# GpSimd takes the low part of five weight quarters in each mixer of a two-layer decoder trunk

## The chip, the cores and the metric

The kernel runs on one core of a Trainium2 chip. The metric is the device time of one execution in microseconds (us). The kernel before takes 1562.98 us, the median of 3 runs (1561.95 to 1563.1).

## The reference

Two layers; in each a mixer sub-layer and a channel sub-layer. The mixer makes one input projection whose columns feed four differential-attention heads and four mLSTM heads, joins them and projects back. The channel sub-layer is a dense SwiGLU in layer 0 and a top-2-of-8 expert SwiGLU in layer 1. The shift, scale and gate of every sub-layer come from the condition `c`.

```python
D_MODEL, SEQ, DEPTH = 1024, 256, 2
def reference(x, c, ...):
    c_act = silu(c)
    for i in range(DEPTH):
        sh1, sc1, g1, sh2, sc2, g2 = split(c_act @ ada_w[i] + ada_b[i], 6)
        h = rmsnorm(x, norm_g[i, 0]) * (1 + sc1) + sh1
        aq, ak, av, mq, mk, mv, mo, mi, mf = split(h @ w_in[i], IN_SPLITS)
        a_out = diff_attention(aq, ak, av, lam, lam_init, dist_bias, attn_norm_g[i])
        q, k = split(silu(causal_dwconv(concat(mq, mk), conv_w[i], conv_b[i])), 2)
        h_m = rmsnorm(sigmoid(mo) * mlstm_chunkwise(q, k, mv, mi + gate_b[i, 0], mf + gate_b[i, 1]))
        y = concat(a_out, h_m) @ w_out[i]
        x = x + g1 * rmsnorm(y, norm_g[i, 1])
        h = rmsnorm(x, norm_g[i, 2]) * (1 + sc2) + sh2
        y = swiglu(h, ...) if i % 2 == 0 else moe_swiglu(h, ...)
        x = x + g2 * rmsnorm(y, norm_g[i, 3])
```

All of it is float32, for 256 tokens.

## The kernel before

**Weights in two parts.** TensorE multiplies in a reduced float32 form (`fp32r`), so each weight quarter (128 x 1024 values, 512 KB) is split into a high and a low part, and each product is three matmuls (L1624 to L1626): high by high, high by low, low by high. A quarter goes through four hands. SyncE loads it into one of 14 `raw` buffers (L420). ScalarE copies it into `w_hi` with rounding (`hi_quarter`, L560). VectorE subtracts, `w_lo = raw - w_hi` (`lo_quarter`, L1001). TensorE multiplies with both. There are four `w_hi` and four `w_lo` buffers.

**One counter orders it.** `PLAN` lists all quarters of layer 0's mixer, the dense channel and layer 1's mixer in the order of loading. Each use of a `raw` buffer adds one to the semaphore `raw_used`: a low part, and also each tile of `ada_w`, which VectorE multiplies by `c` and sums (`ada_sum`, L1051 for a first tile and L1053 for a further one). TensorE waits for `raw_used` before it multiplies a quarter, and SyncE waits for it before it reloads the buffer 14 places on. So the counter must rise in the order of `PLAN`.

**The mixer.** Each of its seven input pieces (aq, ak, av, mq, mk, mv, mo, numbered 0 to 6) is 512 columns in four quarters, so there are 28 steps `s`; piece n, quarter q is step 4n + q. VectorE and ScalarE each have a loop over the 28 steps with the attention and mLSTM work placed by hand between the quarters. The places that matter here, on VectorE:

- in layer 0 an `ada_w` tile stands ahead of the quarter at each of steps 3 to 13, then at 15, 17, 19, 21, 23, 25
- step 9 copies the forget row (L1117); step 12 is the gate chain (L1122 to L1127), then a gate row (L1061, L1062)
- the maximum of scores (L1213) at steps 13, 16, 19, 22; the combination of two probability tables (`combine`, L1224 to L1232) at steps 15, 18, 21, 24
- the causal convolution's taps (L1093) at steps 20 to 22 for mq and 24 to 26 for mk

ScalarE exponentiates the scores (L750) before the high part of step 14, 17, 20, 23. TensorE transposes a head's probabilities (L1810) after steps 12, 15, 18, 21, and may start piece 5 (step 20) and piece 6 (step 24) only when the convolution of mq or mk has left the PSUM banks.

**GpSimd** only starts DMAs in the stretch of the mixers: gate rows, gate weights, and the stabiliser rows, which it stores to DRAM and loads back across all partitions (`stabilisers`, L501 and L503).

Of the kernel before, what the change touches and what calls it, by code (L numbers as in the profile page):

```python
# [28 lines left out]
ALU = mybir.AluOpType  # L29
# [7 lines left out]
L = 2  # L37
# [10 lines left out]
RAW = 14  # L48
MOE_RAW = 21
SPLIT = 4  # L50
# [46 lines left out]
def ada_beside(s):  # L97
    return [tile for tile, at in zip(ADA_BESIDE, ADA_AT) if at == s]
# [13 lines left out]
def late_quarters(t):  # L112
    return [(LATE_ADA[n // 8], n % 8) for n, at in enumerate(LATE_AFTER) if at == t]
# [10 lines left out]
def plan():  # L124

    for n in (0, 2):
        for k in range(8):
            yield ("ada", 0, n), k
    for l in range(L):
        for s in range(4 * len(W_IN)):  # L130
            if l == 0:
                for n, k in ada_beside(s):
                    yield ("ada", 0, n), k
            yield ("in", l, s // 4), s % 4
        for i, (n, q) in enumerate(OUT_FIRST + OUT_LAST):
            yield ("out", l, n), q
            if l == 0:
                for n, k in ada_beside(28 + i):
                    yield ("ada", 0, n), k
        if l == 0:  # L140
            for i in range(len(GROUPS)):
                for q in range(4):
                    yield ("ffn", 0, i), q
                    for piece, part in late_quarters(4 * i + q):
                        yield ("ada", *piece), part

PLAN = list(plan())
RAW_AT, SPLIT_AT = {}, {}
for _p, _q in PLAN:  # L150
    RAW_AT[_p, _q] = len(RAW_AT)
# [32 lines left out]
def trunk(nc, x, c, rel_bias, ada_w, ada_b, norm_g, w_in, gate_b, conv_w, conv_b, lam_vec, attn_norm_g,  # L184
          mlstm_norm_g, w_out, ffn_w1, ffn_w3, ffn_w2, router_w, moe_w1, moe_w3, moe_w2, tables, out):
    with ExitStack() as ctx:
# [5 lines left out]
        def sem(name):  # L192
            if name not in sems:
                sems[name] = ctx.enter_context(nc.semaphore(name))
            return sems[name]

        raw = sb("raw", [P, RAW, QW])
        w_hi = sb("w_hi", [P, SPLIT, QW], F32R)
        w_lo = sb("w_lo", [P, SPLIT, QW], F32R)  # L200
# [204 lines left out]
        def gw_load(eng, n):  # L405

            w = w_in[n].rearrange("(k p) n -> p k n", p=P)[:, :, GATE_COL:GATE_COL + 8] if n < L else \
                router_w[0].rearrange("(k p) n -> p k n", p=P)
            eng.dma_start(gw[:], w).then_inc(sem("gw_loaded"), 16)
# [5 lines left out]
        def _(sync):  # L415
            for r, (p, q) in enumerate(PLAN):
                if r >= RAW:
# [46 lines left out]
        @block.gpsimd  # L464
        def _(pool):

            pool.dma_start(lamc[0:N_BUCKETS, 4:4 + H], rel_bias).then_inc(sem("rel_loaded"), 16)
            gw_load(pool, 0)
            pool.dma_start(lamrow, lam_vec.rearrange("l f d -> (l f) d").partition_broadcast(P)
                           ).then_inc(sem("lam_loaded"), 16)  # L470
            pool.dma_start(gbias[:], gate_b.rearrange("l t h -> (t h) l"), allow_slow_non_contiguous=True
                           ).then_inc(sem("gbias_loaded"), 16)

            def gate_row_loads(l, sub, g, n):

                at = (2 + 3 * sub) * D
                pool.dma_start(grow[:, g, :], ada_b[l, at:at + D].partition_broadcast(P)
                               ).then_inc(sem(f"grow_loaded{2 * l + sub}"), 16)
                pool.dma_start(ngb[:, n, :], norm_g[l, 1 + 2 * sub, :].partition_broadcast(P)
                               ).then_inc(sem(f"grow_loaded{2 * l + sub}"), 16)  # L480

            pool.dma_start(tokens, tables[:, 1536:1538]).then_inc(sem("tokens_loaded"), 16)
            pool.wait_ge(sem("slots_zeroed"), 1)
            pool.dma_start(slot_list[0:NE * P, :].rearrange("(p e) o -> p (e o)", p=P), slot_tab).then_inc(sem("list_zeroed"), 16)

            pool.wait_ge(sem("bias_rows_copied"), 1)
            pool.dma_start(scratch[:, :, :].rearrange("h p n -> p h n"), brows).then_inc(sem("bias_stored"), 16)
            pool.wait_ge(sem("bias_stored"), 16)
            for h in range(H):
                skew = bass.AP(scratch, h * P * 384 + P - 1, [[383, P], [1, S]])  # L490
                pool.dma_start(biasT[:, h, :], skew).then_inc(sem("bias_loaded"), 16)

            pool.wait_ge(sem("ada_taken"), 4)
            gate_row_loads(0, 0, 0, 3)
            pool.wait_ge(sem("gw_split"), 1)
            gw_load(pool, 1)

            def stabilisers(l):

                pool.wait_ge(sem("gate_ready"), l + 1)  # L500
                pool.dma_start(stab_rows[l], grows[0:H, 3, :]).then_inc(sem("stab_stored"), 16)  # L501
                pool.wait_ge(sem("stab_stored"), 16 * (l + 1))
                pool.dma_start(decays[:, :, 0:S], stab_rows[l].partition_broadcast(P)).then_inc(sem("stab_loaded"), 16)  # L503

            stabilisers(0)
            pool.wait_ge(sem("x_added"), 2 * NT)
            pool.wait_ge(sem("ada_taken"), 7)
            gate_row_loads(0, 1, 1, 0)
            gate_row_loads(1, 0, 0, 1)
            gate_row_loads(1, 1, 2, 3)  # L510

            pool.wait_ge(sem("gw_split"), 2)
            gw_load(pool, 2)
            stabilisers(1)

            for i in range(NT):
                pool.wait_ge(sem("xn_ready"), 2 * (7 + i))
                pool.dma_start(xn_rows[i * P:(i + 1) * P, :], xn[:, i, :]).then_inc(sem("rows_stored"), 16)
            pool.wait_ge(sem("rows_stored"), 16 * NT)
            pool.wait_ge(sem("list_zeroed"), 16)  # L520
            pool.wait_ge(sem("places_ready"), 1)
            for j in range(4):
                pool.indirect_dma_start(slot_list[:, :], bass.IndirectOffsetOnAxis(ap=list_at[:, j:j + 1], axis=0),
                                        token_id[:, j % 2:j % 2 + 1], None).then_inc(sem("slots_listed"), 16)
            pool.wait_ge(sem("slots_listed"), 16 * 4)
            pool.dma_start(slot_tab, slot_list[0:NE * P, :].rearrange("(e p) o -> p (e o)", p=P),
                           allow_slow_non_contiguous=True).then_inc(sem("slots_loaded"), 16)
            pool.wait_ge(sem("slots_loaded"), 16)
            for e in range(1, NE):
                pool.wait_ge(sem("gathered"), 2 * e)  # L530
                pool.indirect_dma_start(xr, None, xn_rows[:, :], bass.IndirectOffsetOnAxis(ap=slot_tab[:, e:e + 1], axis=0)
                                        ).then_inc(sem("rows_fetched"), 16)
            pool.wait_ge(sem("gathered"), 2 * NE)
            pool.wait_ge(sem("ye_stored"), 16 * NE)
            for j, dst in enumerate((y_sb[:, 0, :], y_sb[:, 1, :], xr, ye_sb)):
                pool.indirect_dma_start(dst, None, ye_rows[:, :, :].rearrange("e p d -> (e p) d"),
                                        bass.IndirectOffsetOnAxis(ap=rows_at[:, j:j + 1], axis=0)
                                        ).then_inc(sem("rows_back"), 16)
# [450 lines left out]
        def _(dve):  # L989
# [8 lines left out]
            def lo_quarter(src, w, hi):  # L998

                dve.wait_ge(sem("hi_ready"), hi)  # L1000
                nc.vector.tensor_tensor(w_lo[:, w % SPLIT, :], src, w_hi[:, w % SPLIT, :],  # L1001
                                        ALU.subtract).then_inc(sem("raw_used"), 1)

            def plan_quarter(p, q):
                lo_quarter(raw[:, RAW_AT[p, q] % RAW, :], SPLIT_AT[p, q], SPLIT_AT[p, q] + 1)

            roots = [0]
# [36 lines left out]
            def ada_sum(l, n, k):  # L1044

                acc = part(LATE_PLACE[l, n] * NC, D) if (l, n) in LATE_ADA else ada_at[n]
                r = RAW_AT[("ada", l, n), k]
                dve.wait_ge(sem(f"raw_loaded{r % RAW}"), 16 * (r // RAW + 1))
                v = raw_slot(r, True)
                if k == 0:  # L1050
                    ins = nc.vector.tensor_scalar(acc, v, cact[:, k:k + 1], None, ALU.mult)  # L1051
                else:
                    ins = nc.vector.scalar_tensor_tensor(acc, v, cact[:, k:k + 1], acc, ALU.mult, ALU.add)  # L1053
                ins.then_inc(sem("raw_used"), 1)
                dve.wait_ge(sem("raw_used"), r + 1)
# [1116 lines left out]
```

## Time and profile before

| what | value |
|---|---|
| median of the runs | 1562.98 us |
| the profiled execution's own time | 1564.49 us |
| its span | 1562.7 us |
| TensorE matmuls busy | 1513.3 us, 97% of the span |
| VectorE busy | 1335.3 us, 85% |
| ScalarE busy | 1119.2 us, 72% |
| GpSimd busy | 35.6 us, 2%, 47 instructions |
| mean granted TensorE clock | 0.988 of full speed |

Busy shares are means over the whole span. The steps 3 to 27 of layer 0's mixer lie at 47 to 135 us of the span, those of layer 1 at 441 to 531 us; the change touches nothing else. In the rows below, PE is TensorE, DVE VectorE, ACT ScalarE, POOL GpSimd, SPq the DMA queue of SyncE. A matmul's duration in a row includes the time for its results to come out; the pace is the distance between starts.

### The profile page before, as it was taken

How to read it: one execution, taken by the hardware profiler on the slowest of the kernel's cores; microseconds unless marked ns; L12 is line 12 of the kernel's file. 1: busy time of each engine (PE TensorE's matmuls, PEld its weight loads, DVE VectorE, ACT ScalarE, POOL GpSimd, SP SyncE). 2: the span in 40 equal slices, each digit the busy share in tenths (PEclk: the TensorE clock that was granted, in tenths of full speed). 3: DMA queues.
4: the chain of work that ended last, by engine and by line, in shares of the span. 5: the costliest groups of instructions: out<-in, count | busy, mean ns of one | idle time of the engine just before them, and what ended most of it. 6: DMA issues, size and time to landing. Idle time of an engine off the chain costs nothing.

```text
span 1562.7 us, 22953 instructions
## 1 busy us (share of the span) xinstructions
PE 1513.3 (97%) x7335; PEld 1253.3 (80%) x7335; DVE 1335.3 (85%) x1510; ACT 1119.2 (72%) x1430; POOL 35.6 (2%) x47
## 2 busy tenths in 40 slices
PE   5989999999999988999999999999999999999997
PEld 3888788888788867888888888888888888888885
DVE  6898888787657768989989999989999999999997
ACT  2666644444456676888888888788788888888875
POOL 2000000000000001000000000000000000000100
PEclk9999999999989999999999999999999999999999
DMA  9976799999444538999999999999999999999990
GB/s 356 392 280 216 246 354 330 330 321 338 153 114 158 148 102 273 394 396 394 393 392 372 392 375 373 393 379 370 393 378 371 393 378 373 390 360 377 397 378 29
DMA packets 214308, 506.01 MB, mean 324 GB/s; under 512 B 16962, under 2 KB 17220, under 8 KB 214244
## 3 DMA queue, kind: packets, MB, share of 16 engines
q1 hardware_dynamic: 207072, 485.55, 85.5%
q0 software_dynamic: 4224, 13.75, 2.4%
q10 hardware_dynamic: 2948, 5.90, 1.0%
q8 instruction: 35, 0.57, 0.1%
q14 instruction: 29, 0.24, 0.0%
HBM read 498.05 MB, written 7.09 MB: 323 GB/s over the span
## 4 chain that ended last, share of the span: by engine, by line
PE 88%; DVE 6%; ACT 3%; issue 2%; DMA 1%; SPq 0%; ACTq 0%; DVEq 0%
PE PS L1624 27%; PE PS L1626 27%; PE PS L1625 27%; PE PS L1629 3%; PE PS L1956 2%; DVE w_lo L1001 2%; DMA raw<-in_ada_w 1%; ACT w_hi L560 1%; ACT area L649 1%; DVE grow L1053 1%; DVE area L1093 1%; PE PS L2061 0%; SPq L420 0%; ACT xn L610 0%; ACT area L750 0%
## 5 line engine op out<-in xcount | busy, mean ns | idle before, releaser
L1001 DVE TENSOR_TENSOR w_lo<-raw,w_hi 128x1024 fp32r<-128x1024 f32 x604 | 722.6, 1222 | 123.8 <-ACT w_hi L560 108.3
L560 ACT ACTIVATE w_hi<-raw 128x1024 fp32r<-128x1024 f32 x604 | 629.7, 1058 | 235.4 <-PE PS L1626 221.8
L1624 PE MATMUL PS<-w_hi,hT_hi 128*128 128x512 f32 x1280 | 505.2, 395 | 8.2 <-DVE area L1093 4.0
L1626 PE MATMUL PS<-w_hi,hT_lo 128*128 128x512 f32 x1280 | 499.7, 390 | 0.0
L1625 PE MATMUL PS<-w_lo,hT_hi 128*128 128x512 f32 x1280 | 499.4, 390 | 0.0
L1624 PEld LDWEIGHTS PS<-w_hi,hT_hi 128*128 128x128 f32 x1280 | 241.2, 188 | 60.7 <-DVE area L1093 4.6
L1001 DVE TENSOR_TENSOR w_lo<-area,w_hi 128x1024 fp32r<-128x1024 f32 x224 | 266.5, 1221 | 22.3 <-ACT w_hi L560 17.4
L1626 PEld LDWEIGHTS PS<-w_hi,hT_lo 128*128 128x128 f32 x1280 | 241.0, 188 | 50.8
L1625 PEld LDWEIGHTS PS<-w_lo,hT_hi 128*128 128x128 f32 x1280 | 241.3, 189 | 49.3 <-issue 0.7
L560 ACT ACTIVATE w_hi<-area 128x1024 fp32r<-128x1024 f32 x224 | 233.2, 1060 | 32.6 <-PE PS L1626 32.4
L1624 PE MATMUL PS<-w_hi,sT_hi 128*128 128x512 f32 x560 | 223.7, 399 | 2.1 <-DVE w_lo L1001 2.1
L1626 PE MATMUL PS<-w_hi,sT_lo 128*128 128x512 f32 x560 | 219.3, 392 | 0.0
L1625 PE MATMUL PS<-w_lo,sT_hi 128*128 128x512 f32 x560 | 218.3, 390 | 0.0
L1624 PEld LDWEIGHTS PS<-w_hi,sT_hi 128*128 128x128 f32 x560 | 105.6, 189 | 24.1 <-DVE w_lo L1001 4.2
L1626 PEld LDWEIGHTS PS<-w_hi,sT_lo 128*128 128x128 f32 x560 | 105.4, 188 | 22.9
L1625 PEld LDWEIGHTS PS<-w_lo,sT_hi 128*128 128x128 f32 x560 | 105.8, 189 | 20.3
L1053 DVE SCALAR_TENSOR_TENSOR area<-raw,cact,area 128x1024 f32<-128x1024 f32 x70 | 89.5, 1279 | 3.3 <-DMA raw<-in_ada_w 3.1
L838 ACT ACTIVATE sT_hi<-PS 128x512 fp32r<-128x512 f32 x70 | 41.2, 599 | 54.4 <-PE PS L1956 54.4
L1624 PE MATMUL PS<-hT_hi,w_hi 128*128 128x256 f32 x256 | 76.0, 297 | 1.2 <-DVE w_lo L1001 0.7
L1625 PE MATMUL PS<-hT_lo,w_hi 128*128 128x256 f32 x256 | 73.2, 286 | 0.0
L1626 PE MATMUL PS<-hT_hi,w_lo 128*128 128x256 f32 x256 | 73.2, 286 | 0.0
L833 ACT ACTIVATE area<-PS 128x512 f32<-128x512 f32 x70 | 41.2, 600 | 24.2 <-PE PS L1626 24.2
(236 smaller groups left out, 1027.6 us busy)
## 6 DMA issues: line engine op xcount, KB each, us to landing
raw<-in_moe_w SPq DMA_DIRECT2D x448, 512.0 KB, 6.2
area<-in_moe_w SPq DMA_DIRECT2D x224, 512.0 KB, 6.0
raw<-in_ada_w SPq DMA_DIRECT2D x96, 512.0 KB, 6.1
raw<-in_ffn_w SPq DMA_DIRECT2D x84, 512.0 KB, 5.2
raw<-in_w_in SPq DMA_DIRECT2D x56, 512.0 KB, 6.1
raw<-in_w_out SPq DMA_DIRECT2D x16, 512.0 KB, 3.7
ye_rows_dram<-area ACTq DMA_DIRECT2D x8, 512.0 KB, 6.7
grow<-in_ada_b POOLq DMA_DIRECT2D x4, 512.0 KB, 7.3
```

The source lines that it names most:

```text
L560: nc.scalar.activation(w_hi[:, w % SPLIT, :], src, ACT.Copy).then_inc(sem("hi_ready"), 1)
L649: ins = nc.scalar.activation(htmp[:, b % 2, j * S:(j + 1) * S], PS[:, banks[b], j * S:(j + 1) * S], ACT.Identity, bias=bias(k), scale=scal ...
L833: ins = nc.scalar.activation(hidden[:, b, :], PS[:, ps.gate_bank(b), :], ACT.Silu)
L838: ins = nc.scalar.activation(sT_hi[:, :, ps.turned_cols(ch, b)], PS[:, ps.turn_bank(b, ch), :].rearrange("p (a b) -> p a b", a=4), ACT.Copy)
L1001: nc.vector.tensor_tensor(w_lo[:, w % SPLIT, :], src, w_hi[:, w % SPLIT, :], ALU.subtract).then_inc(sem("raw_used"), 1)
L1053: ins = nc.vector.scalar_tensor_tensor(acc, v, cact[:, k:k + 1], acc, ALU.mult, ALU.add)
L1093: ins = nc.vector.scalar_tensor_tensor(qk[:, n, tap:S], psv[:, 0:S - tap], wt, qk[:, n, tap:S], ALU.mult, ALU.add)
L1624: nc.tensor.matmul(dst, a_hi, b_hi, start=start, stop=False, skip_group_check=True)
L1625: nc.tensor.matmul(dst, a_hi, b_lo, start=False, stop=False, skip_group_check=True)
L1626: return nc.tensor.matmul(dst, a_lo, b_hi, start=False, stop=stop, skip_group_check=True)
L1629: return nc.tensor.matmul(dst, a, b, start=start, stop=stop, skip_group_check=True)
L1956: ins = nc.tensor.transpose(PS[:, ps.turn_bank(b, c2), f * P:(f + 1) * P], hidden[:, b, f * P:(f + 1) * P], ident)
```

## The change

GpSimd computes `w_lo` of quarter 2 of pieces 1, 2, 4, 5 and 6 (steps 6, 10, 18, 22, 26) in both mixers, ten quarters in all. It waits for the high part and for every earlier use of a `raw` buffer, subtracts, and raises `raw_used`. VectorE leaves these quarters out, and its next use of a `raw` buffer (a low part or an `ada_w` tile) waits until `raw_used` shows GpSimd's.

```diff
+POOL_FIRST, POOL_LAST = (1, 2), (4, 5, 6)
+POOL_LO = {(("in", l, n), 2) for l in range(L) for n in POOL_FIRST + POOL_LAST}
...
+            def lo_quarters(l, pieces):
+                for n in pieces:
+                    r, w = RAW_AT[("in", l, n), 2], SPLIT_AT[("in", l, n), 2]
+                    pool.wait_ge(sem("hi_ready"), w + 1)
+                    pool.wait_ge(sem("raw_used"), r)
+                    nc.gpsimd.tensor_tensor(w_lo[:, w % SPLIT, :], raw[:, r % RAW, :], w_hi[:, w % SPLIT, :],
+                                            ALU.subtract).then_inc(sem("raw_used"), 1)
+
+            lo_quarters(0, POOL_FIRST)
             stabilisers(0)
+            lo_quarters(0, POOL_LAST)
...
             gw_load(pool, 2)
+            lo_quarters(1, POOL_FIRST)
             stabilisers(1)
+            lo_quarters(1, POOL_LAST)
...
+            def pool_lo_done(r):
+                if PLAN[r - 1] in POOL_LO:
+                    dve.wait_ge(sem("raw_used"), r)
+
             def plan_quarter(p, q):
+                if (p, q) in POOL_LO:
+                    return
+                pool_lo_done(RAW_AT[p, q])
                 lo_quarter(raw[:, RAW_AT[p, q] % RAW, :], SPLIT_AT[p, q], SPLIT_AT[p, q] + 1)
...
                 r = RAW_AT[("ada", l, n), k]
+                pool_lo_done(r)
                 dve.wait_ge(sem(f"raw_loaded{r % RAW}"), 16 * (r // RAW + 1))
```

The lines of the kernel after the change are higher by 17 at VectorE's low part (L1001 is L1018) and by 27 at the `ada_w` tiles (L1053 is L1080).

VectorE's queue in layer 0 before the change, from the `ada_w` tile of step 6 to that of step 8:

```order
L1053 SCALAR_TENSOR_TENSOR area<-raw,cact,area 128x1024 [waits raw_loaded11]
L1001 TENSOR_TENSOR w_lo<-raw,w_hi 128x1024 [waits hi_ready,raw_used]
L1053 SCALAR_TENSOR_TENSOR area<-raw,cact,area 128x1024 [waits raw_loaded13]
L1001 TENSOR_TENSOR w_lo<-raw,w_hi 128x1024 [waits hi_ready,raw_used]
L1111 MEMSET area 4x256 [waits gates_done]
L1112 TENSOR_SCALAR area<-PS,gbias 8x256 [waits dve_step]
L1053 SCALAR_TENSOR_TENSOR area<-raw,cact,area 128x1024 [waits raw_loaded1]
```

And after it, the same stretch:

```order
L1080 SCALAR_TENSOR_TENSOR area<-raw,cact,area 128x1024 [waits raw_loaded11]
L1080 SCALAR_TENSOR_TENSOR area<-raw,cact,area 128x1024 [waits raw_loaded13,raw_used]
L1018 TENSOR_TENSOR w_lo<-raw,w_hi 128x1024 [waits hi_ready,raw_used]
L1138 MEMSET area 4x256 [waits gates_done]
L1139 TENSOR_SCALAR area<-PS,gbias 8x256 [waits dve_step]
L1080 SCALAR_TENSOR_TENSOR area<-raw,cact,area 128x1024 [waits raw_loaded1]
```

The low part of step 6 is gone, and the two `ada_w` tiles that stood on its two sides now follow each other, the second with the new wait. Steps 10 and 11 of layer 0 read the same, with the L1078 tile second.

GpSimd's queue around the same place before the change, from the gate weights to the stabiliser rows and the gate rows behind them:

```order
L409 DMA gw<-in_w_in 128x8x8 [waits gw_split]
L501 DMA stab_rows_dram<-area 4x256 [waits gate_ready]
L503 DMA area<-stab_rows_dram 128x4x256 [waits stab_stored]
L477 DMA grow<-in_ada_b 128x1024 [waits ada_taken,x_added]
L479 DMA area<-in_norm_g 128x1024
```

And after it:

```order
L413 DMA gw<-in_w_in 128x8x8 [waits gw_split]
L515 ISA
L515 TENSOR_TENSOR w_lo<-raw,w_hi 128x1024 [waits raw_used,hi_ready] x2
L505 DMA stab_rows_dram<-area 4x256 [waits gate_ready]
L507 DMA area<-stab_rows_dram 128x4x256 [waits stab_stored]
L515 TENSOR_TENSOR w_lo<-raw,w_hi 128x1024 [waits raw_used,hi_ready] x3
L481 DMA grow<-in_ada_b 128x1024 [waits ada_taken,x_added]
L483 DMA area<-in_norm_g 128x1024
```

## Rows read from the trace of the kernel before

**Rows 1.** The page, parts 1 and 6 (KB each, us to landing).

```profile
PE 1513.3 (97%) x7335; PEld 1253.3 (80%) x7335; DVE 1335.3 (85%) x1510; ACT 1119.2 (72%) x1430; POOL 35.6 (2%) x47
...
grow<-in_ada_b POOLq DMA_DIRECT2D x4, 512.0 KB, 7.3
```

**Rows 2.** Chain that ended last, 56 to 135 us: start, us, what.

```profile
67.53 0.14 PE PS L1626
...
68.61 1.06 ACT w_hi L560
...
86.85 0.76 DVE area L1232 x2
...
113.77 1.56 DVE area L1093 x4
```

**Rows 3.** VectorE in time, layer 0: start, us, instruction, [idle before <-releaser].

```profile
54.33 1.28 DVE L1053 SCALAR_TENSOR_TENSOR area<-raw,cact,area 128x1024 f32<-128x1024 f32 x1
55.65 1.22 DVE L1001 TENSOR_TENSOR w_lo<-raw,w_hi 128x1024 fp32r<-128x1024 f32 x1
56.79 1.28 DVE L1053 SCALAR_TENSOR_TENSOR area<-raw,cact,area 128x1024 f32<-128x1024 f32 x1
...
65.24 1.28 DVE L1053 SCALAR_TENSOR_TENSOR area<-raw,cact,area 128x1024 f32<-128x1024 f32 x1
...
67.69 0.75 DVE L1051 TENSOR_SCALAR grow<-raw,cact 128x1024 f32<-128x1024 f32 x1
69.77 1.23 DVE L1001 TENSOR_TENSOR w_lo<-raw,w_hi 128x1024 fp32r<-128x1024 f32 x1 [1.33 <-ACT w_hi L560]
...
73.54 0.41 DVE L1127 TENSOR_TENSOR area<-area 4x256 f32<-4x256 f32 x1
...
95.80 0.75 DVE L1232 SCALAR_TENSOR_TENSOR area<-area,att 128x128 f32<-128x128 f32 x2
```

**Rows 4.** VectorE in time, layer 1.

```profile
517.33 1.23 DVE L1001 TENSOR_TENSOR w_lo<-raw,w_hi 128x1024 fp32r<-128x1024 f32 x1 [2.35 <-ACT w_hi L560]
```

**Rows 5.** ScalarE in time, layer 0.

```profile
52.69 1.06 ACT L560 ACTIVATE w_hi<-raw 128x1024 fp32r<-128x1024 f32 x1 [1.56 <-DMA raw<-in_w_in]
...
63.78 1.28 ACT L731 ACT_TABLE_LOAD   x1
...
68.61 1.05 ACT L560 ACTIVATE w_hi<-raw 128x1024 fp32r<-128x1024 f32 x1
```

**Rows 6.** GpSimd in time.

```profile
47.73 1.00 POOL L409 DMA_DIRECT2D gw<-in_w_in  x1 [8.95 <-DVE gw_lo L1103]
74.24 0.54 POOL L501 DMA_DIRECT2D stab_rows_dram<-area  x1 [25.51 <-DVE area L1127]
```

**Rows 7.** Tile raw, 40 to 130 us: from issue to landing.

```profile
DMA to landing us min/median/max: 3.4/12.1/16.1
```

**Rows 8.** TensorE in time, layer 0.

```profile
64.61 0.28 PE L1624 MATMUL PS<-hT_hi,w_hi 128*128 128x256 f32 x1
...
87.65 0.55 PE L1810 MATMUL PS<-K,area 128*128 128x128 f32 x3 [1.32 <-DVE area L1232]
...
98.38 0.49 PE L1810 MATMUL PS<-K,area 128*128 128x128 f32 x3
...
115.37 0.80 PE L1624 MATMUL PS<-w_hi,hT_hi 128*128 128x512 f32 x1 [2.13 <-DVE area L1093]
```

**Rows 9.** TensorE in time, layer 1.

```profile
513.90 0.50 PE L1624 MATMUL PS<-w_hi,hT_hi 128*128 128x512 f32 x1 [1.64 <-DVE area L1093]
...
527.28 0.50 PE L1624 MATMUL PS<-w_hi,hT_hi 128*128 128x512 f32 x1 [0.24 <-DVE area L1093]
```

**Rows 10.** Stretches: us, busy PE, PEld, DVE, ACT, POOL, then PEclk, DMA share, GB/s.

```profile
115.00:117.00 2.00, 1.63 (x4) 1.34 (x5) 2.00 (x3) 2.00 (x9) 0.00 (x0) 0.60 0.20 80
117.00:119.00 2.00, 2.00 (x7) 1.57 (x6) 1.27 (x2) 1.27 (x3) 0.00 (x0) 0.55 0.67 209
```

## The prediction

> **What bounds the kernel now.** I read part 1 of the page first: TensorE is busy 97% of the span and VectorE 85%, so a saving on VectorE is worth something only where TensorE waits for it [rows 1]. Next I read the chain of waits over layer 0's mixer. It shows TensorE alone up to 67.5 us. Then the chain leaves TensorE: the high part of step 11 on ScalarE at 68.6, VectorE from 69.8, and so on through the gate chain, the maximum of scores and the combination of the first head at 86.85, until TensorE transposes that head at 87.65. It leaves TensorE again at 98.6 and comes back after the convolution at 113.8 to 115.3 [rows 2]. In TensorE's own rows the same places are its waits: 1.32 us before 87.65 and 2.13 us before 115.37 in layer 0 [rows 8], 1.64 us before 513.90 and 0.24 us before 527.28 in layer 1 [rows 9]. Those four are what this change can shorten or lengthen.
>
> Then I read VectorE's rows around the five steps that move. At steps 6 and 10 of layer 0 it works without a pause: an `ada_w` tile, the low part, the next tile. The only slack until 87.65 that matters is the 1.33 us it waits at 69.77 for the high part of step 11 [rows 3]; that high part ran from 68.61 to 69.66 and hung on TensorE's work [rows 5]. So VectorE can fall back by 1.33 us there before the chain moves, and no more.
>
> **What is removed.** Ten low parts of 1.22 us leave VectorE, each worth 1.14 us of its queue, since the tile behind the one at 55.65 begins at 56.79 [rows 3]. What is late next, where it goes? At steps 18, 22 and 26 of layer 0 and all five of layer 1 the next quarter waits for ScalarE's high part or VectorE has slack; in layer 1 the quarter behind step 22 waited 2.35 us for it [rows 4], and the convolution that TensorE waits for at 115.37 and 513.90 stands ahead of the low part of step 22, not behind it. So the saving there is worth nothing. The same holds for 527.28: its convolution follows a VectorE queue that was started again by the 2.35 us wait, behind the quarter that went. I cost eight of ten places at 0, the cover being these waits. If the cover were gone, each could give back at most 1.14 us.
>
> **What is added at steps 6 and 10 of layer 0.** The tile of step 7 must now wait for GpSimd, and GpSimd may begin only when the tile of step 6 has been counted. There is nothing between the two on VectorE, so the whole of GpSimd's work lies on VectorE's path, where its own 1.14 us was. Queued behind the wait are the low part of step 7, the forget row, the gate chain, the scores: everything in the chain up to 87.65.
>
> The length of GpSimd's subtraction is in no row; GpSimd's rows are all DMA starts and four tiny fills. From below I bound it by VectorE's own 1.22 us [rows 3], from above by three times that, 3.7 us. I take twice, 2.44 us, near the VectorE row, because two operands of the same size must be read. (The Trainium skill, GPSIMD Engine Reference, section 3.1, gives 1.96 times VectorE's time for a two-input operation on 2048 columns; by it, an estimate would be 2.4 us, and the sum would be 0.2 us less. No row here shows it.) The handovers: ScalarE ended at 69.66 and VectorE began at 69.77, so 0.11 us into VectorE [rows 3, 5]; VectorE ended the gate chain at 73.95 and GpSimd began at 74.24, so 0.29 us into GpSimd [rows 3, 6].
>
> Step 6: the high part is ready at 53.75 [rows 5], the tile ends at 54.33 + 1.28 = 55.61. GpSimd 55.90 to 58.34, VectorE again at 58.45 instead of 56.79: +1.66. Step 10: the tile ends at 66.52, so VectorE begins the next one at 69.36 instead of 67.69: +1.67 [rows 3]. Together 3.33, less the 1.33 of slack, 2.0 us later at the gate chain. Nothing from there to 87.65 absorbs it, so TensorE's wait grows from 1.32 to 3.3 us. The quarters themselves are no problem: TensorE begins step 7 at 64.61 [rows 8], and its low part is ready by 61.
>
> After 87.65 TensorE is continuous up to 98.4, where it transposes the second head without a wait [rows 8], and the second departure of the chain starts from ScalarE's first tap, which waits for TensorE. So the 2.0 us are carried to the end whole.
>
> **The library.** The instruction ahead of GpSimd's first subtraction has no wait, so it starts when the gate weights are issued, at 47.73 + 1.00 = 48.73 [rows 6]. GpSimd is needed at 55.90, so 7.2 us of it are hidden. No row shows such a load. From below it is as ScalarE's table load, 1.28 us [rows 5]; from above the longest landing of a weight quarter in this crowded stretch, 16.1 us [rows 7]. The nearest row by kind is a transfer issued from GpSimd's own queue, 7.3 us from issue to landing for 512 KB [rows 1]. I take 7.3, so 0.1 us is exposed. Were it 12.1, the median landing of a weight quarter here [rows 7], it would be 4.9. The Trainium skill, GPSIMD Engine Reference, section 2.1, says a first call to freshly loaded code pays about 6 us; by it the exposed part would be 0, and the sum 0.1 us less.
>
> **The clock.** After the wait of 2.13 us before 115.37 the granted clock was 0.60 in the next 2 us and 0.55 in the 2 us after [rows 10], that is its lower level of 1.2 GHz for most of it; after the waits of 1.32 and 1.64 us it stayed at full. The lost time was 2 x 0.40 + 2 x 0.45 = 1.7 us. A wait of 3.3 us is longer than the one that brought this, so I expect the clock to fall once more behind 87.65: +1.7 us, all on TensorE's path.
>
> **Sum.** 2.0 + 0.1 + 1.7 = 3.8 us. The profiled execution took 1564.49 us, so its like would take 1568.3. The runs shown have a median of 1562.98, 1.5 lower; on them the sum gives 1566.8 us.
>
> **Rivals.**
>
> *Not slower than can be told (0.2%, 3.1 us): the wait grows but the clock holds, or GpSimd is quick.* With the clock at full speed the sum is 2.1 us, 1565.1. For it: the clock held after waits of 1.32 and 1.64 us, and only one wait of each size is seen. Against: 3.3 us is half as long again as the 2.13 that lowered it. The delay also falls with GpSimd's time, two for one: delay = 2 x (T + 0.40 - 1.14) - 1.33, which is 0 at T = 1.4 us. At T under 1.4, and with the slow stretch behind 115.37 gone because all of it has moved in time, the kernel would be faster by 1.7 us, 1561.3. It decides from T = 1.4, close to VectorE's own time, so it is unlikely, and even then it is within 0.2%.
>
> *The library load is long.* Every us beyond 7.2 adds one at step 6, and TensorE feels it at 87.65 in the same way. At 12.1 us the delay is 2.0 + 4.9 = 6.9, with the clock 8.6, so 1571.6; at 16.1 us, 1575.6. For it: the DMA queues are crowded at 47 to 60 us (landings of 12.1 us in the median). Against: GpSimd's transfers are not in SyncE's queue.
>
> *GpSimd and VectorE get in each other's way.* At steps 22 and 26 GpSimd works while VectorE does the maximum of scores and the last taps, which is the very work TensorE waits for at 115.37, 513.90 and 527.28 and nearly so in layer 0's step 24. If VectorE were held for GpSimd's whole 2.44 us at each of these four, that is 9.8 more, 1576.6. No row shows the two together. The Trainium skill, SBUF — State Buffer, section "Who interferes with whom", says that a VectorE instruction with two SBUF inputs, or in a two-port mode, blocks against a GpSimd one that reads SBUF, and that one with a single SBUF input does not. The scores and the taps read PSUM and one SBUF tile, so by this rule these four places cost 0. What it would hold is the combination of the second head at step 18, whose last row is at 95.80 for 0.75 us [rows 3]. That is 1.8 us before TensorE needs it at 98.38 [rows 8], and TensorE will come 3.7 us later; so it is hidden too.
>
> **Chances.** The forecast, a longer wait with a lower clock and little or nothing of the load exposed: 0.40, own range 1565.8 to 1568.5. The clock holds, or GpSimd is quick: 0.31, 1562.5 to 1566. A long library load: 0.19, 1569 to 1576. Interference: 0.08, 1570 to 1577. Something that gains over 3.1 us: 0.02. The range is 1563.6 to 1573. Slower by over 0.2% gets nearly all of the first, third and fourth: 0.60. Within 0.2%: 0.37. Faster: 0.03.
>
> **What would show it.** Right: GpSimd rows of about 2.4 us at step 6 and 10, VectorE's tiles of steps 7 and 11 waiting for them about 1.6 us beyond the old distance; TensorE's wait before the first head's transposes about 3.3 us and, behind it, a stretch at the lower clock; the waits before piece 5 and 6 as they were. Wrong: a GpSimd row under 1.4 us, or VectorE waiting at step 7 well beyond 2.8 us (the load), or VectorE's L1093 and L1213 counterparts longer than before, or a wait before piece 5 that has shrunk, which would mean that the chain to it was VectorE's after all.

## The result: slower by 0.4%

| | median of 7 runs, us | lowest to highest |
|---|---|---|
| before | 1563.10 | 1561.7 to 1565.1 |
| after | 1568.61 | 1566.94 to 1572.92 |

The ratio is 1.0038 with a 95% interval of 1.0026 to 1.0051, that is 5.9 us (4.1 to 8.0) more. Here and below a difference in us is worked out from the ratio and its interval, which need not be the difference of the two medians (5.5 us here). The profiled execution of the kernel after took 1566.94 us, the quickest of its seven, with a span of 1565.1.

The page of the kernel after, parts 1 and 5 (the group of VectorE's low parts):

```profile
PE 1513.3 (97%) x7335; PEld 1255.2 (80%) x7335; DVE 1327.1 (85%) x1500; ACT 1118.9 (71%) x1430; POOL 62.3 (4%) x57
...
L1018 DVE TENSOR_TENSOR w_lo<-raw,w_hi 128x1024 fp32r<-128x1024 f32 x594 | 710.1, 1222 | 128.2 <-ACT w_hi L577 112.9
```

Against [rows 1] the shares hardly move: GpSimd has 26.7 us more, VectorE 8.2 less (ten low parts fewer would be 12.2), TensorE's work is the same; 3.1 of the 4.0 us between the two are three multiplications that were held, two of them below and one of 0.83 us instead of 0.17 at step 19 of layer 1. Nothing here shows a loss; it has to be read at the waits. GpSimd's rows in time, the two of layer 0 ahead of the stabilisers and step 22 of both layers:

```profile
55.64 2.41 POOL L515 TENSOR_TENSOR w_lo<-raw,w_hi 128x1024 fp32r<-128x1024 f32 x1 [7.05 <-DVE area L1080]
68.02 2.40 POOL L515 TENSOR_TENSOR w_lo<-raw,w_hi 128x1024 fp32r<-128x1024 f32 x1 [9.98 <-DVE area L1080]
...
115.64 2.35 POOL L515 TENSOR_TENSOR w_lo<-raw,w_hi 128x1024 fp32r<-128x1024 f32 x1 [15.04 <-DVE w_lo L1018]
...
513.65 2.37 POOL L515 TENSOR_TENSOR w_lo<-raw,w_hi 128x1024 fp32r<-128x1024 f32 x1 [13.71 <-ACT w_hi L577]
```

One subtraction takes 2.35 to 2.41 us in all ten places. VectorE around those places (start, us, instruction, idle time before it and what ended it):

```profile
54.21 1.28 DVE L1080 SCALAR_TENSOR_TENSOR area<-raw,cact,area 128x1024 f32<-128x1024 f32 x1
58.14 1.28 DVE L1080 SCALAR_TENSOR_TENSOR area<-raw,cact,area 128x1024 f32<-128x1024 f32 x1 [2.65 <-POOL w_lo L515]
...
66.59 1.28 DVE L1080 SCALAR_TENSOR_TENSOR area<-raw,cact,area 128x1024 f32<-128x1024 f32 x1
70.51 0.75 DVE L1078 TENSOR_SCALAR grow<-raw,cact 128x1024 f32<-128x1024 f32 x1 [2.64 <-POOL w_lo L515]
...
114.28 1.21 DVE L1018 TENSOR_TENSOR w_lo<-raw,w_hi 128x1024 fp32r<-128x1024 f32 x1
...
116.63 1.38 DVE L1244 TENSOR_SCALAR att<-att 128x4 f32<-128x4 f32 x1
117.93 1.63 DVE L1120 SCALAR_TENSOR_TENSOR area<-PS,colT,area 128x253 f32<-128x253 f32 x4
...
514.64 1.40 DVE L1244 TENSOR_SCALAR att<-att 128x4 f32<-128x4 f32 x1
```

Two things stand there. At steps 7 and 11 VectorE waits 2.65 and 2.64 us for GpSimd. (It waits for it in the same way, 2.33 us, at the tile of step 19, behind step 18; TensorE does not come to feel that one.) And the multiplication of the four score maxima by -1 (L1244, 128x4 values) takes 1.38 and 1.40 us at step 22. It takes 0.17 us in the kernel before and at the other places where GpSimd does nothing beside it. It ends as GpSimd's subtraction ends, and the third tap (L1120), for which TensorE waits, starts behind it. TensorE's waits:

```profile
61.51 0.59 PE L1656 MATMUL PS<-area,K 8*4 8x256 f32 x2 [0.46 <-DVE area L1139]
...
89.18 0.90 PE L1837 MATMUL PS<-K,area 128*128 128x128 f32 x3 [2.45 <-DVE area L1259]
...
112.86 0.55 PE L1837 MATMUL PS<-K,area 128*128 128x128 f32 x3 [0.59 <-DVE area L1259]
...
119.62 0.57 PE L1651 MATMUL PS<-w_hi,hT_hi 128*128 128x512 f32 x1 [3.34 <-DVE area L1120]
...
517.64 0.50 PE L1651 MATMUL PS<-w_hi,hT_hi 128*128 128x512 f32 x1 [2.86 <-DVE area L1120]
```

Against [rows 8, 9]: before the first head 2.45 instead of 1.32 us, plus a new wait of 0.46 at 61.51; before piece 5 3.34 instead of 2.13 us in layer 0, and 2.86 instead of 1.64 in layer 1. And behind the first head the clock is low, where it was full before. The stretches (us, busy PE, PEld, DVE, ACT, POOL, then granted clock, DMA share, GB/s):

```profile
89.00:91.00 2.00, 1.82 (x9) 1.82 (x10) 2.00 (x9) 0.49 (x1) 0.00 (x0) 0.55 1.03 391
91.00:93.00 2.00, 2.00 (x13) 2.00 (x13) 1.97 (x7) 1.39 (x7) 0.00 (x0) 0.60 1.02 380
```

At piece 5 the kernel after is 4.25 us behind in layer 0 (119.62 against 115.37) and 3.74 us in layer 1 (517.64 against 513.90), though layer 1 adds 1.2 of its own. Some of the loss came back between the layers in this one execution, where the clock happened to be kinder: granted 1.00 and 0.54 at 410 to 430 and 430 to 445 us, against 0.81 and 0.68 before, which is 1.7 us less lost. That closes the sum at layer 1: 4.25 - 1.7 + 1.2 is 3.75. The rest of the way to the 2.4 us by which the spans differ I have not followed. Single executions of one kernel differ by 3 to 6 us here, so the medians decide on the time and the profiles on the waits.

### The profile page after: what moved, and what is told of

It reads as the page before. It is cut to its first block, busy times and chain, and to the rows that moved or that the text cites. A ratio compares the mean times of both kernels' runs of the same rounds, so it can differ in the third digit from the quotient of the medians.

```text
span 1565.1 us, 22971 instructions
## 1 busy us (share of the span) xinstructions
PE 1513.3 (97%) x7335; PEld 1255.2 (80%) x7335; DVE 1327.1 (85%) x1500; ACT 1118.9 (71%) x1430; POOL 62.3 (4%) x57
## 4 chain that ended last, share of the span: by engine, by line
PE 86%; DVE 6%; ACT 2%; issue 1%; POOL 0%; ACTq 0%; DVEq 0%; POOLq 0%
PE PS L1651 27%; PE PS L1653 27%; PE PS L1652 27%; PE PS L1656 3%; PE PS L1983 2%; DVE w_lo L1018 1%; DVE grow L1080 1%; DVE area L1120 0%; PE PS L2088 0%; ACT xn L627 0%; ACT w_hi L577 0%; ACT area L767 0%; ACT area L666 0%; DVE area L1170 0%; PE PS L1682 0%
## 5 line engine op out<-in xcount | busy, mean ns | idle before, releaser
L1018 DVE TENSOR_TENSOR w_lo<-raw,w_hi 128x1024 fp32r<-128x1024 f32 x594 | 710.1, 1222 | 128.2 <-ACT w_hi L577 112.9
L1018 DVE TENSOR_TENSOR w_lo<-area,w_hi 128x1024 fp32r<-128x1024 f32 x224 | 266.4, 1221 | 22.3 <-ACT w_hi L577 17.4
L1080 DVE SCALAR_TENSOR_TENSOR area<-raw,cact,area 128x1024 f32<-128x1024 f32 x70 | 89.5, 1279 | 6.0 <-DMA raw<-in_ada_w 3.0
```

## Theories

**Two places.** The loss comes from (1) steps 6 and 10 of layer 0, where GpSimd's time lies whole on VectorE's path, with the lower clock behind the longer wait in some executions, and (2) step 22 of both layers, where GpSimd holds up the negation. The other six places cost nothing. **Rivals:** each of the ten handovers costs a little, about 0.55 us; or all of it comes from steps 6 and 10 and the clock.

## Experiments: one part of the change at a time

**Steps 6 and 10 of layer 0 alone.** In this and the other runs that change `POOL_LO`, GpSimd's loop goes over the quarters that it names; that part of the edit is left out here.

```diff
-POOL_LO = {(("in", l, n), 2) for l in range(L) for n in POOL_FIRST + POOL_LAST}
+POOL_LO = {(("in", 0, n), 2) for n in POOL_FIRST}
```

> GpSimd takes only steps 6 and 10 of layer 0's mixer. Theory (the change costs by two mechanisms: GpSimd's 2.4 us lie whole on VectorE's path at these two steps, and at step 22 of both layers GpSimd holds up VectorE's negation of the score maxima): the first mechanism alone, 1.5 us of delay at the first head's transposes and 0 to 1.7 us by the clock that may fall behind that longer wait, so 1.5 to 3.3 us over before. The wait before piece 5 stays as before, 2.1 and 1.6 us. Rival (the loss is spread over all ten handovers, about 0.55 us each): 1.1 us over before. Rival (all of the 5.5 us come from these two steps, through the lower clock): 5 us or more.

Measured: 1566.76 us, median of 11, against 1564.11 of before, run beside it; ratio 1.0013 (1.0004 to 1.0022), 2.0 us (0.6 to 3.4). TensorE's waits:

```profile
89.88 0.55 PE L1837 MATMUL PS<-K,area 128*128 128x128 f32 x3 [2.45 <-DVE area L1259]
...
112.05 0.55 PE L1837 MATMUL PS<-K,area 128*128 128x128 f32 x3 [0.60 <-DVE area L1259]
...
117.60 0.50 PE L1651 MATMUL PS<-w_hi,hT_hi 128*128 128x512 f32 x1 [2.14 <-DVE area L1120]
...
513.24 0.50 PE L1651 MATMUL PS<-w_hi,hT_hi 128*128 128x512 f32 x1 [1.64 <-DVE area L1120]
```

The wait before the first head is the 2.45 us of the kernel after, and those before piece 5 are 2.14 and 1.64, as before the change. So at these waits this part does what it was said to, and no more. In this execution the clock did not fall behind the 2.45 us: from one head to the third (89.88 to 112.05) it is 22.17 us, as before the change (87.65 to 109.82), where the kernel after has 23.68 (89.18 to 112.86). The lower clock costs 1.5 us there when it comes. The profiled execution, 1563.79 us, is also no middle one: it is one of three of the eleven at 1563.1 to 1563.9 us, with a mean granted clock of 0.990 or 0.991, while the other eight lie at 1566.0 to 1568.3 us with 0.988 or 0.989.

**Step 22 alone, in both layers.**

```diff
+POOL_LO = {(("in", l, 5), 2) for l in range(L)}
```

> GpSimd takes only step 22 in both mixers. Theory: the negation (128x4) takes 1.4 instead of 0.17 us in both layers and TensorE's wait before piece 5 grows by 1.2 us each, so 2.4 us over before, more where the clock falls behind the longer wait in layer 1. Rival (all of the loss at steps 6 and 10): 0. Rival (0.55 us for each handover): 1.1 us.

Measured: 1567.71 us, median of 12, against 1564.11; ratio 1.0019 (1.0011 to 1.0028), 3.0 us (1.7 to 4.4). VectorE's negation and TensorE's waits:

```profile
114.36 1.39 DVE L1244 TENSOR_SCALAR att<-att 128x4 f32<-128x4 f32 x1
...
117.35 0.80 PE L1651 MATMUL PS<-w_hi,hT_hi 128*128 128x512 f32 x1 [3.36 <-DVE area L1120]
...
514.38 1.40 DVE L1244 TENSOR_SCALAR att<-att 128x4 f32<-128x4 f32 x1
...
517.38 0.50 PE L1651 MATMUL PS<-w_hi,hT_hi 128*128 128x512 f32 x1 [2.87 <-DVE area L1120]
```

The negation takes 1.39 and 1.40 us and the waits before piece 5 grow to 3.36 and 2.87. The rival that knows only steps 6 and 10 falls, and the interval (1.7 to 4.4) leaves out the 1.1 us of the rival with ten equal handovers. Behind the 3.36 us the granted clock was 0.56, 0.50, 0.50 and 0.73 in the four stretches of 2 us from 116 to 124 us, a loss of 3.4 us where before lost 1.7, so this part too can cost something through the clock.

**The other six places.**

```diff
+POOL_LO = {(("in", l, n), 2) for l in range(L) for n in POOL_FIRST + POOL_LAST if n != 5 and (l or n > 2)}
```

> GpSimd takes steps 18 and 26 of layer 0 and 6, 10, 18 and 26 of layer 1, the six places where neither mechanism of the theory is at work. Theory: within 0.5 us of before. Rival (0.55 us for each of ten handovers): 3.3 us over before. TensorE's waits of over 0.5 us should be those of before.

Measured: 1564.09 us, median of 11, against 1564.11; ratio 0.9995 (0.9986 to 1.0004), 0.8 us less (2.2 less to 0.6 more). VectorE's scaling in the combination of the second head at step 18 of layer 0, its negation at step 19 of layer 1, and TensorE's waits:

```profile
96.71 2.70 DVE L1256 TENSOR_SCALAR area<-area,att 128x128 f32<-128x128 f32 x2
...
100.24 0.55 PE L1837 MATMUL PS<-K,area 128*128 128x128 f32 x3 [0.22 <-DVE area L1259]
...
116.86 0.50 PE L1651 MATMUL PS<-w_hi,hT_hi 128*128 128x512 f32 x1 [2.15 <-DVE area L1120]
...
130.60 0.50 PE L1651 MATMUL PS<-w_hi,hT_hi 128*128 128x512 f32 x1 [0.79 <-DVE area L1120]
...
497.53 0.84 DVE L1244 TENSOR_SCALAR att<-att 128x4 f32<-128x4 f32 x1
...
514.83 0.50 PE L1651 MATMUL PS<-w_hi,hT_hi 128*128 128x512 f32 x1 [1.65 <-DVE area L1120]
```

No handover shows a cost: before the first head (1.32 us in this trace, at 89.14) and before piece 5 in both layers TensorE's waits are those of before, and the time is too. The 0.84 us row shows that the negation is held at step 19 of layer 1 too, by the subtraction of step 18; there it hides, for ScalarE comes later anyway. The first row shows a third such case, a larger one: the scaling of the second head's table, also a multiplication from SBUF to SBUF, takes 2.70 us beside the subtraction of step 18 (96.67 to 99.07) instead of 0.55. It brings TensorE a new wait of 0.22 us before the second head, which the wait before the third head gives back: from the first head to the third it is 22.17 us as before. The wait of 0.79 us before piece 6 is not the change's: the run with steps 6 and 10 alone and the one with the reduction form have it too (0.81 and 0.82), and what the three share against before is that the clock held behind piece 5. The three parts measured apart give 2.0 + 3.0 - 0.8 = 4.2 us, just inside the interval of the whole (4.1 to 8.0).

**The kernel after, with the negation in another form.**

```diff
-                nc.vector.tensor_scalar(att[:, h, 0:4], att[:, h, 0:4], -1.0, None, ALU.mult
+                nc.vector.tensor_reduce(att[:, h, 0:4], att[:, h, 0:4].unsqueeze(2), AX, ALU.max, negate=True
```

> The kernel after the change, with the negation of the four score maxima done by a reduction over one element with a negated result instead of a multiplication by -1; the same values, the same place, the same waits. Theory (the multiplication is held while GpSimd works since it wants the path that GpSimd has, not because of its place): its row stays near 0.2 us at step 22, TensorE's wait before piece 5 goes back to 2.1 and 1.6 us, and the time is 2.4 us under the kernel after the change, about 3 us over before. Rival (any VectorE instruction at that place is held until GpSimd is done, or it is the handover of its result that is late): its row is 1.4 us again and nothing changes against the kernel after.

Measured: 1567.01 us, median of 11, against 1564.11; ratio 1.0017 (1.0008 to 1.0026), 2.7 us (1.3 to 4.1) over before, where the kernel after had 5.9. GpSimd's subtraction of step 22, VectorE's new form and its third tap beside it, and TensorE's waits before the first head and piece 5:

```profile
91.92 0.55 PE L1837 MATMUL PS<-K,area 128*128 128x128 f32 x3 [2.43 <-DVE area L1259]
...
118.37 2.36 POOL L515 TENSOR_TENSOR w_lo<-raw,w_hi 128x1024 fp32r<-128x1024 f32 x1 [15.05 <-DVE w_lo L1018]
...
119.36 0.16 DVE L1244 TENSOR_REDUCE att<-att 128x4 f32<-128x4 f32 x1
119.44 1.64 DVE L1120 SCALAR_TENSOR_TENSOR area<-PS,colT,area 128x253 f32<-128x253 f32 x4
...
121.13 0.50 PE L1651 MATMUL PS<-w_hi,hT_hi 128*128 128x512 f32 x1 [2.13 <-DVE area L1120]
...
516.74 0.50 PE L1651 MATMUL PS<-w_hi,hT_hi 128*128 128x512 f32 x1 [1.65 <-DVE area L1120]
```

The reduction runs from 119.36 in 0.16 us, in the middle of GpSimd's 118.37 to 120.73. So it was held for its form, not for its place or by the handover. The waits before piece 5 are 2.13 and 1.65 us again, and what is left of the loss is part (1). The Trainium skill, SBUF — State Buffer, section "Who interferes with whom", names both: a `tensor_scalar` from SBUF to SBUF can enter a two-port mode and then blocks against GpSimd, and `tensor_reduce` never does on trn2. These rows agree, with 1.38 against 0.16 us; and with what it says beside, that an operation with one SBUF input is free, for the score maxima and the taps beside GpSimd keep their lengths (the third tap takes 1.64 us here, most of it in GpSimd's time, as it did before the change).

## Experiments on the clock and the library

**Filler ahead of the first head.** Matmuls without use, in layer 0 alone (the text below says each layer; the edit reached only layer 0), into the bank that the transposes overwrite.

```diff
+                if n == 0:
+                    pe.wait_ge(sem("ada_taken"), 6)
+                    keep_busy(8, PROBS_BANK)
                 pe.wait_ge(sem("probs_ready"), n + 1)
```

> The kernel after the change, with 8 matmuls of 512 columns without use put on TensorE ahead of its wait for the first head's probabilities in each layer, into the bank that the transposes overwrite. In layer 0 they fill some 1.8 of the 2.45 us of that wait. Theory (part of the loss is the lower clock that falls behind this wait in some executions): no stretch at the lower clock begins at 86 to 93 us, the transposes start when they did, and the median is up to 1.5 us under the kernel after, less if few executions had it. In layer 1 TensorE did not wait there, so the filler costs up to 1.8 us of its own unless a later wait absorbs it; the wait before piece 5 (2.9 us) takes it up. Rival (the clock does not hang on this wait): a slow stretch starts there as before and the time is the same or longer.

Measured: 1571.84 us, median of 5, against 1564.02; ratio 1.0048 (1.0034 to 1.0062). The filler was sized wrongly: it is full float32, and 8 of them are 16 records of 7.03 us together, so the transposes came at 94.24 instead of about 90:

```profile
87.38 7.03 PE L1656 MATMUL PS<-K 128*128 128x512 f32 x16
94.24 0.49 PE L1840 MATMUL PS<-K,area 128*128 128x128 f32 x3
```

That is a failed experiment: it says only what one such matmul costs, 0.86 us. With 2 of them:

> The kernel after the change with 2 idle-time matmuls of 512 columns ahead of the wait for the first head's probabilities, in layer 0 alone. The run with 8 of them showed that one takes 0.86 us there, so two fill 1.7 of the 2.45 us. Theory (part of the loss is the lower clock behind this wait): the transposes start when they do in the kernel after, no stretch at the lower clock begins at 86 to 93 us, and the median is 0 to 1.5 us under the kernel after, that is 4 to 5.5 us over before. Rival (the filler itself costs, by the time it takes to end): 0.5 us or more over the kernel after.

TensorE's filler and the transposes behind it:

```profile
88.11 1.88 PE L1656 MATMUL PS<-K 128*128 128x512 f32 x4
90.74 0.55 PE L1840 MATMUL PS<-K,area 128*128 128x128 f32 x3 [0.75 <-DVE area L1259]
```

The wait is down to 0.75 us and no slow stretch begins at 86 to 93 us. The median is 1568.53 us of 12 runs against 1564.07, ratio 1.0025 (1.0016 to 1.0034), 3.9 us over before. That is 2.0 us under the kernel after, where the theory allowed up to 1.5, but the intervals overlap: what the clock adds to the median is not settled by this. What the profiles show before the first head: behind a wait of 2.43 to 2.45 us (kernel after, steps 6 and 10 alone, reduction form) the clock fell in two of three; behind 1.30 to 1.32 us (before, step 22 alone, the other six, step 4 and step 21 below) in none of five. Before piece 5 of layer 0 it is less orderly: behind 3.34 to 3.36 us it fell in all four profiles that have it; behind 2.13 to 2.15 us in two of five (before and step 4 alone); behind the 2.96 us of a run below it held at 1.00, and behind the 1.82 us of another it fell to 0.65 and 0.50. In layer 1 it fell behind 2.86 or 2.87 us in one of four (the run with 8 fillers). So a longer wait had the lower clock behind it more often, but its length alone does not decide.

**The library load.** GpSimd takes one quarter only, step 4 of layer 0: `POOL_LO = {(("in", 0, 1), 0)}`.

> GpSimd takes one quarter only, step 4 of layer 0. Its inputs are ready at about 50.9 us, 2.2 us after the instruction that names the program library can start (48.7), where step 6 left it 7.2 us. Theory (the load takes some microseconds, all hidden at step 6): GpSimd's row starts later than 51.0, and the start less 48.7 is the load's time, 3 to 7 us. Rival (nothing is loaded, the library is there): it starts at 51.0.

One execution was measured. GpSimd's start of the gate weights, VectorE's tile of step 4, and GpSimd's subtraction:

```profile
49.03 1.00 POOL L413 DMA_DIRECT2D gw<-in_w_in  x1 [8.95 <-DVE gw_lo L1130]
...
50.73 1.28 DVE L1080 SCALAR_TENSOR_TENSOR area<-raw,cact,area 128x1024 f32<-128x1024 f32 x1
...
52.17 2.40 POOL L515 TENSOR_TENSOR w_lo<-raw,w_hi 128x1024 fp32r<-128x1024 f32 x1 [2.13 <-DVE area L1080]
```

All is 1.3 us later in this execution. The tile of step 4 ends at 52.01 and GpSimd begins at 52.17, as fast as it answers at any other step, 2.1 us after the last DMA start ends (50.03). So whatever the instruction that names the library does behind that start takes under 2.2 us here, and the load of 3 to 7 us that I expected does not show. The Trainium skill (GPSIMD Engine Reference, section 2.1) has about 6 us for the first call to freshly loaded code; this measurement, of one execution, shows no such time, and it decides here.

## Experiments that look for a gain

If a low part is worth taking off VectorE only where it stands ahead of something that TensorE waits for, then step 21 is the place, ahead of the third tap in both layers; and in layer 0 the `ada_w` tiles ahead of the two combinations are as good a thing to move, with no second engine.

**Step 21 on GpSimd, with the reduction form.** `POOL_LO = {(("in", l, 5), 1) for l in range(L)}`.

> GpSimd takes only step 21 of both mixers, whose low part stands on VectorE between the second tap and the score maxima, ahead of the third tap that TensorE waits for; the negation is the reduction form. Theory (a low part is worth taking where it stands in the chain ahead of a wait of TensorE, with other VectorE work beside it): TensorE's wait before piece 5 shrinks by 1.1 us in each layer, to 1.0 and 0.5, and the time is 2 us under before; a lower clock behind layer 0's wait goes with it. Rival (the handover between VectorE and GpSimd costs as much as it gives): no difference.

Measured: 1564.94 us, median of 11, against 1564.02; ratio 1.0008 (0.9999 to 1.0017). TensorE's waits, and VectorE's wait for ScalarE at step 23 of both layers:

```profile
114.56 0.50 PE L1651 MATMUL PS<-w_hi,hT_hi 128*128 128x512 f32 x1 [0.99 <-DVE area L1120]
...
118.70 1.23 DVE L1018 TENSOR_TENSOR w_lo<-raw,w_hi 128x1024 fp32r<-128x1024 f32 x1 [1.87 <-ACT w_hi L577]
...
121.71 0.55 PE L1837 MATMUL PS<-K,area 128*128 128x128 f32 x3 [0.70 <-DVE area L1259]
...
129.44 0.50 PE L1651 MATMUL PS<-w_hi,hT_hi 128*128 128x512 f32 x1 [1.04 <-DVE area L1120]
...
514.16 0.50 PE L1651 MATMUL PS<-w_hi,hT_hi 128*128 128x512 f32 x1 [0.50 <-DVE area L1120]
...
518.73 1.23 DVE L1018 TENSOR_TENSOR w_lo<-raw,w_hi 128x1024 fp32r<-128x1024 f32 x1 [3.49 <-ACT w_hi L577]
...
521.73 0.55 PE L1837 MATMUL PS<-K,area 128*128 128x128 f32 x3 [1.12 <-DVE area L1259]
```

The waits before piece 5 shrink to 0.99 and 0.50 us, as expected. But others stand behind them: 0.70 us before the last head and 1.04 before piece 6 in layer 0, 1.12 before the last head in layer 1. (Of the 1.04 some 0.8 is no loss to this edit, as the profiles above with the clock held have 0.79 to 0.82 there.) At step 23 VectorE waits 1.87 and 3.49 us for ScalarE's high part, behind the last head's exponentials, and the last combination stands behind that: ScalarE's chain had not moved, and TensorE, earlier by 1.1 us, met it. The expectation missed this; most of the gain was given back one wait later.

**The tiles behind the combinations, nothing on GpSimd.**

```diff
-                        for tile in ada_beside(s):
-                            ada_sum(0, *tile)
+                        if s not in (15, 21):
+                            for tile in ada_beside(s):
+                                ada_sum(0, *tile)
...
+                    if l == 0 and s in (15, 21):
+                        for tile in ada_beside(s):
+                            ada_sum(0, *tile)
```

> The kernel before, with nothing on GpSimd; at steps 15 and 21 of layer 0 the ada_w tile (1.28 us) stands behind the combination of the head's probabilities instead of ahead of it. Theory (VectorE's order sets TensorE's waits of 1.32 and 0.61 us before the transposes): both go to nearly 0 and the time is 1.3 to 1.9 us under before, unless the wait before piece 5 grows by what was won at the second place, in which case 1.3. Rival (TensorE's wait there is set by ScalarE's exponentials): no difference.

Measured: 1563.59 us, median of 11, against 1564.02; ratio 0.9994 (0.9985 to 1.0003), 0.9 us less (2.3 less to 0.5 more). TensorE's one wait in layer 0's stretch:

```profile
114.51 0.50 PE L1628 MATMUL PS<-w_hi,hT_hi 128*128 128x512 f32 x1 [2.96 <-DVE area L1093]
```

The waits before the first and third head are gone, and that before piece 5 is 2.96 us instead of 2.13. Of the 1.93 us won at the two heads 0.83 come back there, which leaves 1.1 us; the interval holds that and 0. The clock held behind the 2.96 us, and there is no wait before piece 6.

**Both together.**

> Step 21 on GpSimd in both layers, the reduction form, and the two tiles behind the combinations. Theory: the gains of the two add, about 3.5 us under before, 1560.5 us. Rival: they share one wait in layer 0, so about 2.5 us.

Measured: 1561.10 us, median of 11, against 1564.02; ratio 0.9981 (0.9972 to 0.9990), 3.0 us less (1.6 to 4.4). TensorE's waits:

```profile
113.98 0.50 PE L1655 MATMUL PS<-w_hi,hT_hi 128*128 128x512 f32 x1 [1.82 <-DVE area L1120]
...
510.04 0.50 PE L1655 MATMUL PS<-w_hi,hT_hi 128*128 128x512 f32 x1 [0.50 <-DVE area L1120]
...
517.62 0.55 PE L1841 MATMUL PS<-K,area 128*128 128x128 f32 x3 [1.13 <-DVE area L1259]
```

Layer 0 now has one wait in this stretch, 1.82 us, where before had three, 4.06 together: 2.2 us less, within the interval of the gain. Layer 1 has 0.50 + 1.13 where it had 1.64, so nothing was won there. It is nearer to the rival's 2.5 us than to the 3.5 of the sum, but the interval holds both. This kernel beats both, before and after; it is the one with the interval wholly under 1.

## Why the prediction came out near and yet short

It said 1566.8 us, with 1563.6 to 1573.0 as range and 0.60 for slower; measured were 1568.61. Its sum was 3.8 us, the measured difference 5.9 (4.1 to 8.0), so the sum lies under the interval, and the time just above the 1565.8 to 1568.5 of its likeliest case.

- **GpSimd's time**: taken 2.44 us, measured 2.35 to 2.41, 1.9 to 2.0 times VectorE's 1.22. (A time of 2.4 us would have taken 0.1 us from the sum, not the 0.2 that the prediction names.)
- **Steps 6 and 10**: forecast +1.66 and +1.67 us; VectorE's tiles stand 3.93 and 3.92 us apart (58.14 - 54.21, 70.51 - 66.59) instead of 2.46 and 2.45 [rows 3], so +1.47 each. The handover into GpSimd takes 0.15 us, not the 0.29 that I took from a DMA start. Less 1.33 of slack that is 1.6 us, and TensorE lost 1.13 + 0.46 = 1.6 by it. The forecast was 2.0. The small wait at 61.51 was not foreseen.
- **The library**: forecast 0.1 us exposed, measured 0. The rival of a long load (0.19) falls.
- **The clock**: forecast +1.7 us behind the first head; it came in this profile and cost 1.5 us (the 23.68 against 22.17 above), but in one profile with the same wait it did not come. I had it as certain within the likeliest case, and came to it with a wait of 3.3 us that was 2.45. Nor did I ask what a longer wait before piece 5 would do: behind 3.34 to 3.36 us the clock fell in four of four profiles, for a loss of 1.7 or 3.4 us, behind 2.13 to 2.15 in two of five, for 1.7.
- **The other eight places at 0**: this is the step that failed. I went through step 22 as score maxima and taps, wrote that they read PSUM and one SBUF tile, and concluded that these places cost 0. Between the two stands the negation, SBUF to SBUF, of 0.17 us, too short to be looked at, and just the form that GpSimd holds. It added 1.2 us to TensorE's wait in each layer, 2.4 in all, and that is more than what the sum lacks. That the forecast time came so near is in part luck: it had 0.4 us too much at steps 6 and 10 and a fall of the clock that does not always come, against the 2.4 that it left out. The interference rival had the right place, with 2.44 us at each of four instead of 1.2 at two; the other two, the taps of step 26, cost nothing, since no such instruction stands there. At step 18 the prediction had the combination of the second head held, and hidden. In the profile of the kernel after it ended as GpSimd began (98.31 and 98.22), but in two others it was as said: the scaling in it took 2.70 us (the other six places) and 2.69 us (2 fillers) instead of 0.55, and TensorE waited 0.22 and 0.21 us. The negation of step 19 in layer 1 was held too, hidden, and was not foreseen.

With this term the sum of the parts is 1.6 + 2.4 + 0 to 1.5 for the clock behind the first head = 4.0 to 5.5 us, and in executions where the clock falls behind piece 5 and would not have done so before, 1.7 or 3.4 us more, less the 0.8 us of wait before piece 6 that is then gone. How much of either is in the median, no run here settles.

## What to carry to other kernels

Work that is handed to a second engine is free only if the first engine has something else to do until the result is needed in its own order; where two instructions of a counted order then stand side by side, the second engine's whole time is on the path. When two engines are made to work at once, go through every instruction that lies between, the shortest too, and ask of each whether it shares a path with the other engine: a 0.17 us instruction became 1.4. And a wait that is shortened is worth only the distance to the next one, so look for the chain of the next wait before counting the gain.

## What the runs showed of the hardware that I had not expected

A multiplication by a constant of 128x4 values from SBUF to SBUF was held on VectorE for 1.2 us by a GpSimd subtraction (1.38 to 1.40 us instead of 0.17), and one of 128x384 values in two instructions for 2.1 us (2.69 and 2.70 instead of 0.55), while a reduction that does the same as the first took 0.16 us beside it. Taps with one input in PSUM and the score maxima kept their lengths. GpSimd begins such an operation 0.15 us after VectorE has counted its last, faster than the one DMA start read here (0.29). A float32 matmul of 512 columns as filler costs 0.86 us at full clock, about four times one in the reduced form, whose starts are 0.23 us apart at 126 to 128 us of the kernel after.
